# The gate scatter of an expert layer: one fp32 product per token becomes two fp32r products

**Profiler page.** One profiled execution on the slowest core, in us unless ns is written; L12 is line 12 of the kernel. 1 busy time (PEld: TensorE's weight loads), 2 busy tenths in 40 slices (PEclk: granted clock), 3 DMA queues, 4 the chain that ended last, 5 costly groups with the idle time before them and its releaser, 6 DMA issues. The chain is left out here.

```text
span 2330.0 us, 36504 instructions
## 1 busy us (share of the span) xinstructions
PE 2236.7 (96%) x14346; PEld 1997.5 (86%) x14346; DVE 1607.6 (69%) x2801; ACT 1179.0 (51%) x2054; POOL 57.4 (2%) x28
## 2 busy tenths in 40 slices
PE   8878999999999999999999999999999999989998
PEld 8877788899999997888888888988888788868887
DVE  7867545999889986666666556766557465686565
ACT  6522444455555445556555445445443544575444
POOL 0131000101000000000000000000000000000000
PEclk9999999999999999999999999999999999999999
DMA  7462324355444445656556556536455655404552
GB/s 268 144 69 95 121 106 174 116 179 181 155 146 153 146 146 184 194 191 196 192 161 228 192 187 233 197 132 217 180 199 184 240 181 194 165 2 163 199 185 104
DMA packets 78306, 390.18 MB, mean 167 GB/s; under 512 B 9771, under 2 KB 12715, under 8 KB 49740
## 3 DMA queue, kind: packets, MB, share of 16 engines
q1 hardware_dynamic: 76684, 383.59, 47.7%
q0 software_dynamic: 1040, 4.19, 1.8%
q10 hardware_dynamic: 432, 0.33, 0.0%
HBM read 382.83 MB, written 5.24 MB: 167 GB/s over the span
## 5 line engine op out<-in xcount | busy, mean ns | idle before, releaser
L251 DVE TENSOR_TENSOR split_slots<-ring,split_slots 128x1024 fp32r<-128x1024 f32 x404 | 482.5, 1239 | 140.1 <-ACT split_slots L242 139.9
L242 ACT ACTIVATE split_slots<-ring 128x1024 fp32r<-128x1024 f32 x404 | 404.2, 1053 | 157.5 <-PE banks L392 140.7
L2913 PE MATMUL banks<-x_transposed,split_slots 128*128 128x512 f32 x1360 | 478.6, 395 | 2.0 <-PEq L456 2.0
L401 DVE SCALAR_TENSOR_TENSOR expert_lo<-ring,expert_hi 128x512 fp32r<-128x512 f32 x512 | 363.4, 715 | 167.4 <-ACT expert_hi L396 166.2
L396 ACT ACTIVATE expert_hi<-ring 128x512 fp32r<-128x512 f32 x512 | 323.9, 633 | 262.4 <-PE banks L392 262.4
L2914 PE MATMUL banks<-x_transposed,split_slots 128*128 128x256 f32 x1360 | 381.6, 281 | 0.0
L2913 PEld LDWEIGHTS banks<-x_transposed,split_slots 128*128 128x128 f32 x1360 | 255.4, 188 | 62.3 <-issue 2.2
L390 PE MATMUL banks<-x_transposed,expert_hi 128*128 128x256 f32 x1024 | 294.7, 288 | 6.6 <-DVE expert_lo L401 6.6
L391 PE MATMUL banks<-x_transposed,expert_hi 128*128 128x256 f32 x1024 | 288.3, 282 | 0.0
L392 PE MATMUL banks<-x_transposed,expert_lo 128*128 128x256 f32 x1024 | 288.2, 281 | 0.0
L2914 PEld LDWEIGHTS banks<-x_transposed,split_slots 128*128 128x128 f32 x1360 | 256.4, 189 | 1.5
(11 more groups left out here) (488 smaller groups left out, 4151.4 us busy)
## 6 DMA issues: line engine op xcount, KB each, us to landing
ring<-in_ffn_w SPq DMA_DIRECT2D x132, 1024.0 KB, 4.8
ring<-in_peer_u SPq DMA_DIRECT2D x128, 512.0 KB, 3.5
ring<-in_peer_v SPq DMA_DIRECT2D x128, 512.0 KB, 4.2
ring<-in_w_in SPq DMA_DIRECT2D x16, 1024.0 KB, 5.2
ring<-in_sgu_w_in SPq DMA_DIRECT2D x16, 1024.0 KB, 4.8
ring<-in_peer_wq SPq DMA_DIRECT2D x8, 1024.0 KB, 5.8
ring<-in_sgu_w_out SPq DMA_DIRECT2D x8, 1024.0 KB, 4.7
ring<-in_kv_w SPq DMA_DIRECT2D x6, 1024.0 KB, 4.8
```

Source lines behind the costliest of these rows:

```text
L242: act.activation(self.parts[:, b, 0, p], self.k.w.slot(g)[:, p], ACT.Copy).then_inc(self.high_done, 1)
L251: ins = dve.tensor_tensor(self.parts[:, b, 1, p], self.k.w.slot(g)[:, p], self.parts[:, b, 0, p].bitcast(F32), ALU.subtract)
L401: return dve.scalar_tensor_tensor(dst, src, scale, hi.bitcast(F32), ALU.mult, ALU.subtract)
L2913: pe.matmul(out(j, slice(0, 2 * SEQ)), lh, k.xT.both[:, c, :, :], start=(c == 0), stop=False)
```

**Starting point.**

- median of 3 runs: 2334.92 us (2330.74 to 2335.11)
- the profiled execution, its span: 2330.0 us
- TensorE busy: 2236.7 us (96%)
- VectorE busy: 1607.6 us (69%)
- ScalarE busy: 1179.0 us (51%)
- scatter products (line 2190): 512 records, first at 597.5 us, last at 862.1 us

**Task.**

```python
gate = jax.nn.softmax(best_v, axis=-1)                    # (256 tokens, 8 heads, 16 picks)
...
u = jnp.take(u_table, eb, axis=0)
act = jax.nn.gelu(jnp.einsum('phkd,pd->phk', u, xb), approximate=False)
wgt = (gb * act).astype(v_table.dtype)
return jnp.einsum('phk,phkd->pd', wgt, jnp.take(v_table, eb, axis=0))
```

**Change tried.** Each token's gate is split into its fp32r rounding and the rest. VectorE makes the one-hot rows times the gate with fp32r output; ScalarE scales these by (rest / rounded gate) into a second tile, `row_onehot_low`, and TensorE takes two fp32r products per token where it took one fp32 product. The high rows keep two buffers, the low rows and the columns have one. The columns of a group are now made behind the multiply of the block before it, no longer along with its rows two blocks ahead. Five small operations on the gates come ahead of the first rows. The dummy products (`stand_in`) take the identity for both operands, and the tile of ones lives only in the first stages.

```diff
--- before.py
+++ after.py
...
-        pe.matmul(k.psum[:, bank, 0:P], k.ident[:, :], k.ones[:, :], start=True, stop=True)
+        pe.matmul(k.psum[:, bank, 0:P], k.ident[:, :], k.ident[:, :], start=True, stop=True)
...
         acts = room.acts
         numbers = k.sb(ctx, "key_numbers", [P, KEYS])
-        picksT = k.sb(ctx, "picks_T", [P, 3, SEQ])
+        picksT = k.sb(ctx, "picks_T", [P, 4, SEQ])
         gelu = k.sb(ctx, "gelu", [P, 2, SEQ])
         with ExitStack() as early:
-            rows, cols = (k.sb(early, name, [P, 2, GROUP, P]) for name in ("row_onehot", "column_onehot"))
+            rows = k.sb(early, "row_onehot_high", [P, 2, GROUP, P], F32R)
+            rows_lo, cols = (k.sb(early, name, [P, GROUP, P], F32R) for name in ("row_onehot_low", "column_onehot"))
+        gate_hi = cols[:, 0:2, :].rearrange("p a n -> p (a n)")
...
@@ -2183,12 +2185,14 @@
                 ins.then_inc(turned, 1)
 
             def scatter(g):
-                pe.wait_ge(onehots, (GROUP + 1) * (g + 1))
+                pe.wait_ge(column_marks, g + 1)
+                pe.wait_ge(row_lows, g + 1)
                 if g >= 4:
                     pe.wait_ge(multiplied, g - 3)
                 for q in range(GROUP):
-                    ins = pe.matmul(k.psum[:, g % 4, q * P:(q + 1) * P], rows[:, g % 2, q, :], cols[:, g % 2, q, :],
-                                    start=True, stop=True)
+                    out = k.psum[:, g % 4, q * P:(q + 1) * P]
+                    pe.matmul(out, rows[:, g % 2, q, :], cols[:, q, :], start=True, stop=False)
+                    ins = pe.matmul(out, rows_lo[:, q, :], cols[:, q, :], start=False, stop=True)
...
+            def rows_low(g):
+
+                act.wait_ge(row_marks, GROUP * (g + 1))
+                if g >= 1:
+                    act.wait_ge(made, g)
+                for q in range(GROUP):
+                    t = GROUP * g + q
+                    ins = act.activation(rows_lo[:, q, :], rows[:, g % 2, q, :].bitcast(F32), ACT.Copy,
+                                         scale=picksT[:, 3, t:t + 1])
+                ins.then_inc(row_lows, 1)
...
@@ -2294,6 +2309,10 @@
                     act.activation(picksT[:, 0:2, :], bank2(k, 4), ACT.Copy).then_inc(copied, 1)
                 for g in scattered_after(m):
                     place(g, m + 1)
+                for g in scattered_after(m + 1):
+                    if g == 0:
+                        act.wait_ge(gate_split, 5)
+                    rows_low(g)
...
@@ -2386,15 +2405,19 @@
                                   over_middle(numbers[:, 0:TOPK], 4 * TOPK), ALU.is_equal).then_inc(hits, 1)
                 assert done[0] == STEPS * (h + 1)
 
-            def onehots_of(g):
+            def mark_rows(g):
                 if g >= 2:
                     dve.wait_ge(made, g - 1)
                 for q in range(GROUP):
                     t = GROUP * g + q
                     dve.tensor_scalar(rows[:, g % 2, q, :], numbers[:, :], picksT[:, 0, t:t + 1], picksT[:, 2, t:t + 1],
-                                      ALU.is_equal, ALU.mult).then_inc(onehots, 1)
-                dve.tensor_tensor(cols[:, g % 2, :, :], over_middle(numbers[:, :], GROUP),
-                                  over_last(picksT[:, 1, GROUP * g:GROUP * (g + 1)], P), ALU.is_equal).then_inc(onehots, 1)
+                                      ALU.is_equal, ALU.mult).then_inc(row_marks, 1)
+
+            def mark_columns(g):
+                if g >= 1:
+                    dve.wait_ge(made, g)
+                dve.tensor_tensor(cols[:, :, :], over_middle(numbers[:, :], GROUP),
+                                  over_last(picksT[:, 1, GROUP * g:GROUP * (g + 1)], P), ALU.is_equal).then_inc(column_marks, 1)
 
             def gate_block(m):
 
@@ -2450,21 +2473,30 @@
             while lows[0] < 2 * (FIRST_SCATTER + 2):
                 fill(2 * (FIRST_SCATTER + 2))
             dve.wait_ge(turned, 2)
+            link = linker(dve, gate_split)
+            link(dve.tensor_copy(gate_hi, k.psum[:, 5, 0:SEQ]))
+            link(dve.tensor_tensor(picksT[:, 3, :], k.psum[:, 5, 0:SEQ], gate_hi.bitcast(F32), ALU.subtract))
+            link(dve.tensor_scalar(picksT[:, 2, :], gate_hi.bitcast(F32), 1e-30, None, ALU.max))
+            link(dve.reciprocal(picksT[:, 2, :], picksT[:, 2, :]))
+            link(dve.tensor_tensor(picksT[:, 3, :], picksT[:, 3, :], picksT[:, 2, :], ALU.mult))
             dve.tensor_copy(picksT[:, 2, :], k.psum[:, 5, 0:SEQ]).then_inc(copied, 1)
             dve.wait_ge(copied, 2)
             for g in range(2):
-                onehots_of(g)
+                mark_rows(g)
+            mark_columns(0)
             next_group = 2
             for m in range(FIRST_SCATTER, KEYS):
                 fill(2 * (m + 3))
                 fill(2 * (m + 3))
                 for g in scattered_after(m + 2):
                     if g >= next_group:
-                        onehots_of(g)
+                        mark_rows(g)
                 if scattered_before(m) > 0:
                     gate_block(m)
                 for g in scattered_after(m):
                     multiply(g, m + 1)
+                for g in scattered_after(m + 1):
+                    mark_columns(g)
```

More of the change, by code:

```diff
@@ L422, in __init__ @@
         self.ident = self.sb(ctx, "ident", [P, P])
-        self.ones = self.sb(ctx, "ones", [P, P])
         self.cols = self.sb(ctx, "parameter_columns", [P, NCOLS])
@@ L1840, in __init__ @@
         self.consts = sb("constants_sb", [P, NCONST, P])
+        k.ones = sb("ones", [P, P])
         self.conv = sb("convolved_T", [P, 20, SEQ])
@@ L2113, in pick_and_run_experts @@
         (landed, numbered, q_copied, scored, score_copied, found, hits, chosen, reduced, vs, expd, turned, copied,
-         gelus, gated, onehots, made, placed, multiplied, w_high, w_low, v_done, added) = (k.sig.new() for _ in range(23))
+         gelus, gated, row_marks, column_marks, row_lows, gate_split, made, placed, multiplied, w_high, w_low, v_done, added) = (k.sig.new() for _ in range(26))
         STEPS = 35
```

**After the run.** New time over old: 1.0139, so slower.

| | before | after |
|---|---|---|
| median | 2333.24 us (2330.74 to 2335.11, 4 runs) | 2365.06 us (2361.01 to 2366.05, 4 runs) |
| span of the profiled execution | 2330.0 us | 2362.7 us |

The ratio is 1.0139, 95% interval 1.0125 to 1.0152: the change costs 32 us.

A forecast was written before the change was run, and what follows sets the result against it. TensorE sets the pace, VectorE 10% behind; a scattered block stays at 3.74 us as VectorE's longer round offsets TensorE's gain, and the start adds 3 us. Sum 0 to +3 us and a tail: 2339 us, range 2322 to 2380.

The forecast's parts named there:

- TensorE's gain: In the U products with scatter: eight 128-column fp32r products take 0.47 us instead of 0.90, 27 us over 64 groups, not expected to arrive.
- its tail: In the scatter: 128-column fp32r product costs as much as 256, average 3.96 us, 2352 us; at twice that cost, 2397 us.
- The lost buffer averages with TensorE's own part: In scattered blocks: VectorE's 4.2 us round and TensorE's 2.8 plus 0.47 us average to 3.74 us a block, as before.
- the columns' round: From the end of block m's products to the end of VectorE's round, before scatter m+1: 4.1 us, 4.2 on average.
- the formula: Scattered block's pitch: (4.2 + 2.8 + 0.47) / 2 = 3.74 us, from VectorE's round, TensorE's products and the scatter.
- The start of the scatter: Ahead of the first scatter: five linked operations of some 0.42 us and the second group's rows, 1.1 us, add 3 us.
- ScalarE holds: In the scatter stage: ScalarE, 25 us busy of 50, takes about 1 us more per group and holds.
- a cheap product: In the scatter: a 128-column fp32r product needs half of a 256-column one's 0.117 us, so eight take 0.47 us.
- its wide upper end: The whole kernel's time: the predicted range reaches up to 2380 us; slower was given 0.47.

The follow-up runs named there:

- the start shortened: Changed kernel without the gate split's maximum, reciprocal and multiply, and with the first columns ahead of the second group's rows: 2360.22 us, ratio 1.0119.

**Why the change made the kernel slower, and where the prediction was right and wrong.**

**The main cause.** The change moves the making of a group's one-hot columns from two blocks ahead to the very end of VectorE's round, behind the multiply of the block before, where before there were two buffers and now is one. One buffer forbids making them two blocks ahead; it doesn't ask for the last place in the round. The next scatter then hangs on a chain from the end of one block's products through ScalarE's gelu and high part, the low part, the rows, the gate block, the multiply and the columns: 4.1 us early in the stage and 4.5 us late (the longer pitches), where TensorE has 3.73 us of work. With the late single-buffered columns alone, in the old kernel with its fp32 product, the time went from 2333.3 to 2355.9 us (ratio 1.0101), and the stretch from the second scatter to the last went from 260.05 to 281.45 us, as in the changed kernel (281.52). That is 21.5 of the 32.7 us between the two profiled executions. With the columns put ahead of the gate block and the multiply, in the same one buffer, the changed kernel fell from 2365.1 to 2350.1 us. No run kept two buffers and made the columns late.

**TensorE's gain, 27 us in the forecast: wrong.** The forecast took a 128-column fp32r product for half of a 256-column one, eight in 0.47 us. They start 0.11 us apart, like the 256-column ones and like the records of the old fp32 products, so a group takes 0.9 us as before. Two fp32r products per token alone, with everything else as it was, took 2333.6 us against 2333.3, ratio 1.0001. The prediction named this case as its tail ("may cost as much as one of 256") and priced it at 2352 us. It was the likely case that was mis-chosen.

The Trainium skill, "TensorE: Matmul & The Clock Gate", section "LDWEIGHTS (loading the stationary operand)", gives the time of a weight load in ns as its number of columns over 1.2. For 128 columns that is 107 ns, an estimate from this page of the Trainium skill. The trace agrees with it in size at full clock, 0.11 us from load to load; at a granted clock of 0.50 the loads were 0.21 us apart. Each narrow product brings a load of its own, so that it is the load which sets the 0.11 us is the reading that fits; a shortest distance of the products themselves would look the same, and no run here kept the weights and left out the load.

**The lost buffer averages with TensorE's own part: right in kind.** The forecast had the columns' round, 4.2 us on average, and TensorE's part alternate, since a scatter that waits delays the end of the next block's products, and so the scatter behind them finds its columns ready. The trace shows this: pitches of 3.73 and 4.11 us by turns early in the stage, 3.75 and 4.50 late. The twenty long pitches are 4.29 us on average, close to the 4.2 of the forecast (which counted from 702.33, the start of the scatter, where the record of the last product ends at 702.50). With 0.9 us a group in the formula, (4.2 + 2.8 + 0.9) / 2 gives 3.95 us, and the mean of the 52 pitches between neighbouring blocks is 3.95 us, against 3.74 before: 11.0 us of the loss.

**The blocks without a scatter: not in the sum.** Ten blocks have no scatter. The forecast has no term for them. There TensorE needs only 2.8 us and reaches the next scatter sooner, while the columns come no earlier: from the scatter before such a block to the one after it takes 7.51 to 7.73 us instead of 6.57. That is 10.5 us, nearly as much as the averaging itself. The two make the 21.5 us.

**The start of the scatter, 3 us in the forecast: too small.** It took each of the five added operations on the gates for 0.42 us, and the second group's rows for 1.1 us. The reciprocal of 128 x 256 elements took 1.75 us, so that the five took 3.5 us (596.45 to 599.93), and with the rows TensorE's stop went from 1.0 to 5.5 us. Then came what the forecast had no term for: at a granted clock of 0.50 the first block took 6.8 us instead of 3.7. Together 7.6 us. With the start shortened the stop was 2.8 us and the time 2360.2 us, and the half clock remained.

**ScalarE holds: right.** The four scalings of a group overlap and take 1.27 us (about 1 us in the forecast), 81 us in all. Without them behind the first group the kernel took 2361.4 us with the same 281.5 us in the loop.

**The sum.** 21.5 us in the loop, 4.5 of stop, 3.1 of half clock behind it; that is 29.1 of the 32.7 us between the two profiled executions. The forecast of 2339 us had the direction and a range that holds 2365, yet for its middle it counted on a cheap product that doesn't exist, and it missed the ten blocks without a scatter, the reciprocal and the clock. Even its tail, which had the product's cost right, was 13 us short. That the range holds the measured time is owed to its wide upper end and not to the sum. Of the other 3.6 us, 1.5 are a second stretch at half clock, ahead of the V products (its rows stand further down), and 2.1 are spread over the rest of the program and were not traced to a cause.

**What to carry to other kernels.**

When a buffer is taken away, don't only ask whether the engine that fills it has time on average; follow the round from the event that frees it to the event that needs it, and compare that with the shortest distance of two uses, not with the mean one. Where a tile must stay single, make it early in the round and not last: here the same work with the columns ahead of the gate block and the multiply gave 15 of 32 us back. And don't take a product of half the columns for half the time without a row that shows it: splitting one fp32 product of 128 columns into two fp32r products had nothing to give.

**What the runs showed of the hardware.**

- A 128 x 128 fp32r product with 128 moving columns starts every 0.11 us, one with 256 every 0.117 us, and one with 512 every 0.23 us (910.80 and 911.03 below). From 512 to 256 columns the time halves; from 256 to 128 it falls by 5%. A fp32 product of 128 columns takes 0.225 us (four in 0.90), as much as two of the narrow fp32r products.
- Half the clock isn't told by the length of the stop alone. Ahead of the V products TensorE stops for 3.1 us in the old and in the changed kernel. The old one goes on at full clock; in the changed one the granted clock is 0.50 until 910.2 us, seven products in 3.1 us that take 1.6 at full clock. The kernels with late columns alone and with two products alone go on at full clock there, the three variants of the changed kernel at half; what decides it is not shown. In the changed kernel's timeline:

```profile
907.08 0.77 PE L390 MATMUL banks<-expert_hi,weighted_split 128*128 128x512 f32 x1 [3.07 <-issue]
...
908.50 0.63 PE L390 MATMUL banks<-expert_hi,weighted_split 128*128 128x512 f32 x1
908.93 0.63 PE L391 MATMUL banks<-expert_lo,weighted_split 128*128 128x512 f32 x1
...
910.80 0.40 PE L390 MATMUL banks<-expert_hi,weighted_split 128*128 128x512 f32 x1
911.03 0.40 PE L391 MATMUL banks<-expert_lo,weighted_split 128*128 128x512 f32 x1
```

- At the first scatter a stop of 1.0 us left the granted clock at 1.00 (the old kernel, and the one with two products alone). Behind a stop of 2.0 us it was 0.50 for part of the next block, which took 5.3 us; behind stops of 2.8 and 5.5 us the block took 6.1 to 6.8 us:

```profile
596.00:598.00 2.00, 2.00 (x11) 2.00 (x10) 1.14 (x4) 0.43 (x1) 0.00 (x0) 0.50 0.23 66
598.00:600.00 2.00, 2.00 (x16) 2.00 (x15) 1.39 (x5) 0.36 (x1) 0.00 (x0) 0.76 0.59 197
```

These are windows of the kernel with late columns alone, after its stop of 2.0 us. The Trainium skill's "TensorE: Matmul & The Clock Gate", section "What's actually happening", has the clock at either 1.2 or 2.4 GHz, the lower one after idle time. The granted 0.50 and the distance of the loads, 0.21 us for 0.11, agree.
- VectorE's reciprocal of 128 x 256 elements took 1.75 us, a copy of the same size 0.42 us.
